# A hybrid attention and MLP layer: a 20th ring place for weights, a space of its own for the last group's output, and its mix at tile 73

## What was changed

- SBUF: the descriptor space is 1,024 bytes. All small columns, `ones` and `pick` among them, lie packed in one tensor of 229 numbers. `reverse` and `share` lie in natq's space, which is written only after their last use. The ring so has 20 places.
- The plan: the last ring place is a single one, the double ones end ahead of it.
- The last group's output goes to oT_last and oT_pad_last, in keys_at behind kT_b and v_b, where v_c was (the values of C, dead after C's mix). A POOL step pad_last at tile 64 clears oT_pad_last once C's mix is copied out.
- MIX_END is 74: the last mix stands at 72.5, keys+5 is free from 74, and resid (with the halo rows and the conv table) is loaded at 74.

```diff
+COLUMNS = 229
-SPARE_END, MIX_END, A_END = 62, 90, 86
+SPARE_END, MIX_END, A_END = 62, 74, 86
...
-             70.5, MIX_END - 1.75]
+             70.5, MIX_END - 1.5]
...
     put(MIX_END, ("resid",))
+    put(SPARE_END + 2, ("pad_last",))
...
-    pick = tensor("pick", [HALO], F32, place(32))
...
-    reverse = tensor("reverse", [ROWS], F32, place(ROWS * 4))
+    reverse = tensor("reverse", [ROWS], F32, natq_at)
...
-    ones = tensor("ones", [1], F32, place(32))
-    share = tensor("share", [P // COL_GROUPS], F32, place(P // COL_GROUPS * 4))
+    share = tensor("share", [P // COL_GROUPS], F32, natq_at + 288)
...
-    def column(name, n):
-        return tensor(name, [n], F32, place(4 * n))
...
+    columns, taken = tensor("columns", [COLUMNS], F32, place(COLUMNS * 4)), 0
+
+    def column(n):
+        nonlocal taken
+        taken += n
+        assert taken <= COLUMNS
+        return columns[:, taken - n:taken]
...
+    at = (at + 31) // 32 * 32
...
+    oT_last = tensor("oT_last", [4, OWN], F32, keys_at + 24576)
+    oT_pad_last = tensor("oT_pad_last", [4, PAD + HALO + PAD], F32, keys_at + 24576 + 4 * OWN * 4)
+    assert keys_at + 24576 + 4 * (OWN + PAD + HALO + PAD) * 4 <= X2_AT
+
+    def own_heads(at):
+
+        return oT[:, at] if at < OT_RING else oT_last[:]
+
+    def edge_heads(at):
+
+        return oT_pad[:, at] if at < OT_RING else oT_pad_last[:]
...
-    wide_places += [(max(left[a], left[a + TILE]), a, TILES) for a in ring_slots[1::2]]
-    single_places.append((left[SPARE], SPARE, SPARE_END))
+    wide_places += [(max(left[a], left[a + TILE]), a, TILES) for a in ring_slots[1:-1:2]]
+    single_places += [(left[SPARE], SPARE, SPARE_END), (left[ring_slots[-1]], ring_slots[-1], TILES)]
...
+            elif kind == "pad_last":
+
+                pool.wait_ge(oT_ready, 1)
+                nc.gpsimd.memset(oT_pad_last[:], 0.0).then_inc(pad_ready, 1)
...
             elif kind == "mix":
-                at = OUT_GROUPS.index(step[1]) % OT_RING
+                at = OUT_GROUPS.index(step[1])
                 act.wait_ge(shared_full, shared_value)
-                act.wait_ge(pad_ready, 1)
-                copy(oT_pad[:, at, :, PAD:PAD + HALO], heads4(shared)[:, :, OWN:])
-                copy(oT[:, at], heads4(shared)[:, :, 0:OWN], oT_ready)
+                act.wait_ge(pad_ready, 1 + (at == OT_RING))
+                copy(edge_heads(at)[:, :, PAD:PAD + HALO], heads4(shared)[:, :, OWN:])
+                copy(own_heads(at), heads4(shared)[:, :, 0:OWN], oT_ready)
...
-    nc = bacc.Bacc("TRN2", target_bir_lowering=False, num_devices=CORES, dynamic_dma_scratch_size=4096)
+    nc = bacc.Bacc("TRN2", target_bir_lowering=False, num_devices=CORES, dynamic_dma_scratch_size=1024)
```

More of the change, by code:

```diff
@@ L373, in trunk_kernel @@
     conv_par = tensor("conv_par", [FT, 4], F32, kmask_at)
-    def column(name, n):
-        return tensor(name, [n], F32, place(4 * n))
[L378 to L386, removed]
+    columns, taken = tensor("columns", [COLUMNS], F32, place(COLUMNS * 4)), 0
[4 more added lines that the diff above has]
+        return columns[:, taken - n:taken]
+    ss_x, mean_sq, rstd1, rstd1q, iw = column(4), column(32), column(4), column(2), column(8)
+    k_ss, k_rstd, q_ss, q_rstd = column(32), column(32), column(8), column(8)
+    top8, neg_max, row_sum = column(8), column(8), column(8)
+    sink_exp, inv_sum, sinks, neg_sinks = column(8), column(8), column(8), column(8)
+    ratio = column(8)
+    far_bias, ones, pick = column(HEADS), column(1), column(HALO)
+    lam_sum, lam_exp, neg_lam = column(2), column(2), column(2)
+    ss2, ss2_sum, rstd2, flag = column(4), column(1), column(1), column(1)
+    rstd2g, rstd2_dup, halo_ss = column(1), column(1), column(1)
+    at = (at + 31) // 32 * 32
     ring = (nc.sbuf_usable_end - at) // TILE
@@ L1028, in _ @@
                 nc.scalar.activation(a_squares[:], bank[AV_BANK][:, 0:4 * ROWS], ACT.Square).then_inc(a_squared, 1)
-                at, gain = OUT_GROUPS.index(0) % OT_RING, par[:, PA_SUB:PA_SUB + 1]
+                at, gain = OUT_GROUPS.index(0), par[:, PA_SUB:PA_SUB + 1]
                 act.wait_ge(pad_ready, 1)
-                copy(oT_pad[:, at, :, PAD:PAD + HALO], heads4(AV_BANK)[:, :, OWN:], None, gain)
-                copy(oT[:, at], heads4(AV_BANK)[:, :, 0:OWN], a_copied, gain)
+                copy(edge_heads(at)[:, :, PAD:PAD + HALO], heads4(AV_BANK)[:, :, OWN:], None, gain)
+                copy(own_heads(at), heads4(AV_BANK)[:, :, 0:OWN], a_copied, gain)
             elif kind == "mix":
-                at = OUT_GROUPS.index(step[1]) % OT_RING
+                at = OUT_GROUPS.index(step[1])
                 act.wait_ge(shared_full, shared_value)
-                act.wait_ge(pad_ready, 1)
-                copy(oT_pad[:, at, :, PAD:PAD + HALO], heads4(shared)[:, :, OWN:])
-                copy(oT[:, at], heads4(shared)[:, :, 0:OWN], oT_ready)
+                act.wait_ge(pad_ready, 1 + (at == OT_RING))
+                copy(edge_heads(at)[:, :, PAD:PAD + HALO], heads4(shared)[:, :, OWN:])
+                copy(own_heads(at), heads4(shared)[:, :, 0:OWN], oT_ready)
             elif kind == "osquare":
@@ L1289, in _ @@
             elif kind == "ascale":
-                at = OUT_GROUPS.index(0) % OT_RING
+                at = OUT_GROUPS.index(0)
                 b, _, full = uses[("aspread",)][0]
@@ L1294, in _ @@
                 dve.wait_ge(a_copied, 1)
-                edge = oT_pad[:, at, :, PAD:PAD + HALO]
+                edge = edge_heads(at)[:, :, PAD:PAD + HALO]
                 linked(v.tensor_tensor(edge, edge, rstd[:, :, OWN:], ALU.mult))
-                v.tensor_tensor(oT[:, at], oT[:, at], rstd[:, :, 0:OWN], ALU.mult).then_inc(a_ready, 1)
+                v.tensor_tensor(own_heads(at), own_heads(at), rstd[:, :, 0:OWN], ALU.mult).then_inc(a_ready, 1)
             elif kind == "oevac":
@@ L1512, in mm @@
                     acc_emptied[OUT_BANKS[c]] = (resid_ready, c + 1)
-                own_rows(i, OUT_BANKS[c], turn == 0, turn == turns - 1, lambda k: oT[:, at % OT_RING, m % 4 + k, :])
+                own_rows(i, OUT_BANKS[c], turn == 0, turn == turns - 1, lambda k: own_heads(at)[:, m % 4 + k, :])
                 if turn % 2:
@@ L1518, in mm @@
                     halo_rows(i, OUT_HALO, i == OUT_AT + 1, i == UP_AT - 1,
-                              lambda n, k: oT_pad[:, at % OT_RING, 2 * n + k, PAD - HALO * c:PAD - HALO * c + COLS * HALO])
+                              lambda n, k: edge_heads(at)[:, 2 * n + k, PAD - HALO * c:PAD - HALO * c + COLS * HALO])
             elif i < DOWN_AT:
```

## What the kernel has to compute

```
h = rms_norm(x); proj = h @ w_in                     # 2048 x 4424 columns: q, k, v of three kinds of heads, an indexer
A, 4 heads: (softmax(q0 k0) - lam softmax(q1 k1)) v, chunk-causal, rms_norm of the result
B, 8 heads: softmax over the own and the former chunk of 64 keys, with a learned sink
C, 4 heads: softmax over the 128 keys that the indexer scores highest
x = x + concat(A, B, C) @ w_out                      # 2048 x 2048
g, u = split(rms_norm(x) @ w_up)                     # 2048 x 11264
x = x + (gelu(causal_conv3(g)) * u) @ w_down         # 5632 x 2048
```

## The kernel as it stood

| | |
|---|---|
| runs | 766.66, 675.22, 673.8 us; median 675.22 |
| profiled execution | 675.66 us |
| its span, slowest core (7) | 673.9 us |
| spans of the cores | 665.1 to 673.9 us |
| busy share of the span | PE 94%, DVE 27%, ACT 24%, POOL 8% |
| DMA | 202.72 MB, mean 301 GB/s |

### Its profile

The page is one execution under the profiler, slowest core; times in us unless marked ns, Lnnn a source line. Parts: engine busy times, 40 slices in busy tenths (PEclk is TensorE's granted clock), DMA queues, the critical chain, the costliest instruction groups (busy, mean ns, idle before and its releaser), DMA issues.

```text
span 673.9 us, 7570 instructions; the slowest of 8 cores (665.1 to 673.9 us)
## 1 busy us (share of the span) xinstructions
PE 631.9 (94%) x3020; PEld 324.0 (48%) x3020; DVE 181.2 (27%) x404; ACT 163.2 (24%) x334; POOL 54.6 (8%) x86
## 2 busy tenths in 40 slices
PE   4999999999999999999999999999999999866667
PEld 3877678787988992223333333333333333211112
DVE  3664879734436410031110111011101100000000
ACT  5867632522236530010210111011101110000000
POOL 2000000262622000100000000000000000000000
PEclk9999999999999999999999999999999999998998
DMA  7999927599998599999999999999999999999992
GB/s 209 293 302 335 329 90 244 165 305 314 326 318 272 173 299 336 325 327 326 330 337 333 332 328 335 324 342 325 341 335 336 333 338 321 345 326 334 334 329 89
DMA packets 40621, 202.72 MB, mean 301 GB/s; under 512 B 4816, under 2 KB 11744, under 8 KB 21578
## 3 DMA queue, kind: packets, MB, share of 16 engines
q1 hardware_dynamic: 39882, 200.66, 90.4%
q0 software_dynamic: 704, 1.58, 1.2%
HBM read 201.65 MB, written 0.57 MB: 300 GB/s over the span
## 4 chain that ended last, share of the span: by engine, by line
PE 82%; DMA 15%; DVE 1%; ACT 1%; issue 0%; SPq 0%; ACTq 0%
PE bank L1535 23%; PE bank L1401 15%; DMA w_two<-in_w_down 14%; PE bank L1386 7%; PE bank L1387 7%; PE bank L1388 7%; PE bank L1475 6%; PE bank L1408 5%; PE bank L1417 2%; PE bank L1442 2%; PE bank L1712 2%; PE bank L1664 2%; PE bank L1558 1%; DMA w_raw<-in_w_ckv 1%; PE bank L1587 1%; PE bank L1675 1%
## 5 line engine op out<-in xcount | busy, mean ns | idle before, releaser
L1535 PE MATMUL bank<-w_two,x2T 128*66 128x512 f32 x280 | 122.9, 594 | 0.0
L1401 PE MATMUL bank<-w_two,gated 128*64 128x512 f32 x296 | 73.8, 635 | 23.3 <-DMA w_two<-in_w_down 23.3
L1401 PE MATMUL bank<-w_two,x2T 128*64 128x512 f32 x336 | 79.3, 601 | 0.1
L1535 PEld LDWEIGHTS bank<-w_two,x2T 128*66 128x66 f32 x280 | 37.9, 138 | 82.8 <-issue 82.8
L1357 DVE SCALAR_TENSOR_TENSOR conv<-bank,conv_par,conv 128x64 f32<-128x64 f32 x88 | 18.9, 278 | 217.2 <-ACT conv L1067 216.8
L1386 PE MATMUL bank<-w_hi,acts_hi 128*128 128x512 f32 (+2 forms) x192 | 73.1, 381 | 2.1 <-DVE w_lo L1120 1.8
L1387 PE MATMUL bank<-w_lo,acts_hi 128*128 128x512 f32 (+2 forms) x192 | 71.5, 373 | 0.0
L1388 PE MATMUL bank<-w_hi,acts_lo 128*128 128x512 f32 (+2 forms) x192 | 71.2, 371 | 0.0
L1401 PEld LDWEIGHTS bank<-w_two,gated 128*64 128x64 f32 x296 | 20.2, 143 | 75.6 <-DMA w_two<-in_w_down 40.5
L1120 DVE TENSOR_TENSOR w_lo<-w_raw,w_hi 128x1024 fp32r<-128x1024 f32 (+1 forms) x40 | 45.3, 1145 | 12.5 <-ACT w_hi L869 12.3
L869 ACT ACTIVATE w_hi<-w_raw 128x1024 fp32r<-128x1024 f32 (+1 forms) x40 | 38.4, 990 | 27.9 <-PE bank L1388 25.7
(11 more groups left out here) (225 smaller groups left out, 614.9 us busy)
## 6 DMA issues: line engine op xcount, KB each, us to landing
w_two<-in_w_up SPq DMA_DIRECT2D x77, 1024.0 KB, 27.3
w_two<-in_w_down SPq DMA_DIRECT2D x37, 1024.0 KB, 31.2
w_raw<-in_w_in SPq DMA_DIRECT2D x32, 512.0 KB, 17.3
w_two<-in_w_out SPq DMA_DIRECT2D x15, 1024.0 KB, 14.8
w_two<-in_w_q SPq DMA_DIRECT2D x11, 1024.0 KB, 9.6
w_raw<-in_w_up SPq DMA_DIRECT2D x22, 512.0 KB, 26.0
w_two<-in_x_and_v SPq DMA_DIRECT2D x8, 1024.0 KB, 14.7
w_raw<-in_w_down SPq DMA_DIRECT2D x13, 512.0 KB, 32.1
```

Of the source, the lines that this page charges most:

```text
L1401: ins = nc.tensor.matmul(bank[b][OWN * k:OWN * (k + 1), :], lhs(k), tile_of(i)[:, k, :], start=first, stop=last)
L1535: ins = nc.tensor.matmul(bank[b][0:ROWS, :], x2T[:, 2 * j + part, :], tile_of(i)[:, part, :], start=j == 0 and part == 0, stop=j == PAIRS ...
```

## Measured

The kernel needs nearly the same time, 0.31% less.

The changed kernel takes 671.59 us (median of 16 runs, 670.41 to 674.16) beside 673.82 for the kernel before on the same chip: ratio 0.9969, 95% interval 0.9960 to 0.9978. That is 2.1 us less, 1.5 to 2.7; 2.85 were forecast, a time of 672.4 reckoned from the 675.22 us of three runs. The profiled execution took 672.26 us, 3.4 us less than that of the kernel before: these are two single executions, and the medians are 2.2 apart. In one group of four experiments (e5 to e8) cores 0 to 3 ran at a lower clock throughout, in the kernel before as well, and those four are compared by the mean span of cores 4 to 7 over the executions in which these kept the full clock.

The account below looks back on a forecast made before the run. Transfers were taken to bound the end, through bytes landed before the last DMA hole at 232 us. -3.15 for the 20th place and +0.3 for a new hole gave -2.85 us: 672.4 us, range 670.0 to 676.6.

Parts of the forecast that it names:

- The end is set by the transfers: Whole run: last idle moment of the DMA engines, plus remaining bytes by their rate, plus 8.4 us, gives the end.
- Only bytes that land before 232 us shorten the end: After the last hole, at 232 us, buffers freed earlier only deepen a queue that is never empty.
- The 20th place is worth 3.15 us: Ring: one megabyte more landed by 232 us, 1.049 MB at 333 GB/s, 3.15 us off the end.
- keys+5 from tile 74: 0: Place free at tile 74, not 90: pair 118 goes earlier, after the last hole; 0, from -0.5 to +0.3 us.
- The mix: 1.4 us of TensorE, a new hole of 0.3: Last mix moved to 72.5: tile 74 counted 1.4 us later, DMA hole near 242 us of 0.3, between 0 and 1.5.
- resid, 0: resid, halo rows and conv table loaded at tile 74, not 90, on POOL: same bytes, 0 us, bounds 0 and 0.5.
- descriptor space, 0: 1 KB of descriptor space, bias loads on POOL at 139 us: taken as 0, possible hold up to 8.8 us per load.
- columns, 0: Packed columns, reverse and share at new addresses: same instructions, 0, from -0.3 to +0.3 us.
- given back: Rival: tile 74 counted 2.8 us later still, queue empty 3.15 us around 243; 675.2 us, chance 0.20.
- More than the megabyte: Rival: more queued pairs bring 232 to 242 us up to 333 GB/s, 1.7 us more; 670.5 us, chance 0.09.
- Slower: Rival: descriptor space holds POOL at 139 us for one 8.8 us landing; 675.7 to 680 us, 0.09; beyond 2%, 0.02.
- the first wait of TensorE for w_down: Sign that the forecast is right: this wait in the late part comes some 10 us later.

Follow-up runs that it names:

- e5: Kernel before with only the new addresses and 1 KB of descriptor space, 19 places: 665.5 us against 665.8 (mean span, cores 4 to 7).
- e8: Changed kernel with resid, halo rows and conv table loaded at tile 90 as before: 663.5 us against 665.8 before (mean span, cores 4 to 7).
- h2: e1 with four single places paired into double ones from tile 146: 669.45 us, ratio 0.9941 to the kernel before.
- e7: e1 with the last mix's product made three times, at 265 us: 668.4 us against 665.8 before (mean span, cores 4 to 7).
- h3: Changed kernel with four single places paired into double ones from tiles 124 and 120: 667.33 us, ratio 0.9908 to the kernel before.
- e2: Changed kernel without its 20th place (ring of 19, plan of before): 666.41 us, ratio 0.9994 to the kernel before.
- h1: Kernel before, on the packed columns and 1 KB descriptor space, four single places paired into double ones from tiles 98 and 114: 670.47 us, ratio 0.9953.
- e1: Changed kernel without its tile 74 (mix back at 88.25, keys+5 and resid at 90), 20th place kept: 668.41 us, ratio 1.0027 to the kernel before.
- e3: Changed kernel with two ring places (one double place) fewer, 18 in all: 666.14 us, ratio 0.9993 to the kernel before.
- e6: Changed kernel with the last mix's product made three times, at 233 us: 664.5 us against 665.8 before (mean span, cores 4 to 7).
- h4: h3 with the last mix at 73.75 in place of 72.5: 666.70 us, ratio 0.9898 to the kernel before.

## Afterwards

### Why the prediction was right or wrong

- *The end is set by the transfers.* Right: the last landing and the end moved together, 3.5 us in the profiled execution.
- *Only bytes that land before 232 us shorten the end.* This step failed. The queue is hardly ever empty between 232 and 270 us in the kernel before, but it is thin, and a lead of a megabyte makes it thinner. In the place alone pairs 110 to 128 wait for the same tiles as before, so the lead is used up waiting at 242 and 250 us (h2: +1.04 MB at 232, 0 at 300). I read a share of 1 as a queue with room to spare; e7 shows that 1.8 us of TensorE at 265 us come through almost in full.
- *The 20th place is worth 3.15 us.* Right as the worth of the whole change in bytes (0.98 and 1.00 MB at 300 us, 2.9 to 3.0 us), wrong as to which part earns it. The place makes the lead and can't keep it.
- *keys+5 from tile 74: 0.* The term that was missed. It lets pairs 118 to 128 go two tiles earlier and pair 132 four, and so carries the lead over: 2.2 us by h3 against h2, 3.9 by the change against the place alone. Without the 20th place the plan has no use for it (e2).
- *The mix: 1.4 us of TensorE, a new hole of 0.3.* 1.2 us, and 0.7 + 0.3 us of holes at 242 and 250 us in the profiled execution.
- *resid, 0; descriptor space, 0; columns, 0.* Right by e8 and e5, within 0.5 us.
- *Not in the sum:* one pair more in single places from w_up on, 0.3 to 0.4 us by h1 and h3.

With the holes of the slowest core the sum is -3.15 + 1.0 + 0.35 = -1.8 us in place of -2.85; with the bytes of all cores at 300 us it is -2.9 + 0.35 = -2.55. 2.1 (1.5 to 2.7) were measured, between the two. That the forecast lay near this was in part luck: by its mechanism the place alone would have given 3.15 us, and it gave none. The change happened to hold the earlier release of keys+5 as well, which the prediction had put at 0. The time, 671.59 for 672.4, flatters it too, as the kernel before came out at 673.82 and not at 675.22.

Of the rivals, "given back" did not come for the change, but is what the place alone shows, and there it is worse: 1.8 us slower than before. It had tile 74 as its cause, where the unmoved release of the later pairs is. "More than the megabyte" falls by the windows, 294 and 251 GB/s where it needed 333. "Slower", POOL held at 139 us, falls by the 1.53 us of the two issues, and by e5. One marker was missed as well: the first wait of TensorE for w_down should have come some 10 us later, and stands at 579.6 us before and after on the slowest cores, 3.4 us later on core 7 and 3.4 earlier on core 2. The gain is in the landings, and I did not follow why it doesn't show there.

Left open: why the place alone (e1) is slower than before, when with doubles it is not. Of the 1.8 us by the slowest core, the mean span of all eight cores has 0.9 +- 0.2, so about half is a wider spread among cores; its one single pair more makes 0.3 to 0.4 us of it, and the rest is not explained. Left open too is why a double place (e3) was worth 1.6 us and not 3, why only half of e6's time came through, and what makes single pairs slow: the rows of 4,096 bytes, the source, in which each row is half of 8,192 bytes, or that they are two loads and not one. A packing of single pairs in two whole blocks would tell the first two apart, and wasn't tried.

### What to carry to other kernels

A buffer that comes free earlier makes a lead, and the lead lasts only if each later transfer's own release comes earlier too: write the plan's waits side by side for every transfer until the queue is deep, not up to the last hole. Take the depth of a queue from the times of issue and landing, not from its busy share. When places are cut from what is left over, put them next to each other, so that one load with long rows fills them.

### What the hardware showed

- Two loads of 128 rows x 4,096 bytes (each row half of 8,192 in memory) take 0.3 to 0.4 us longer in a full queue than one load of 128 x 8,192 bytes, and 144 packets more.
- A DMA share near 1 says nothing of how much is queued: 0.99 from 268 to 272 us in the place alone became 0.70 when 1.8 us of TensorE were put ahead of tile 90. Nor is the rate a sure sign: with few pairs queued it was 276 GB/s (share 0.93), 317 (1.01) and 371 (0.93), and 333 from 300 to 560 us. The median time from issue to landing in the changed kernel grew from 14.9 us for w_out to 27.0 for w_up and 31.6 for w_down (double loads).
- The kernel before took 666.7 us on one chip and 673.5 on another; only ratios within a chip are compared here. The version to keep is h4, 1.0% below the kernel before.
